# Gathering the first expert's features straight from x in a gMLP layer with sixteen experts on one Trainium2 core

## The chip, the cores and the metric

The kernel runs on one core of one Trainium2 chip. The metric is the device time of one execution in microseconds. Three runs of the kernel before took 1212.89, 1213.0 and 1215.32 us, median 1213.0. The profile comes from a further execution, which took 1215.39 us.

The engines are named as in the profile: PE is TensorE's matmul, PEld its weight load, DVE is VectorE, ACT is ScalarE, POOL is GpSimd, SP is SyncE, whose queue (SPq) issues nearly all DMAs. L1268 is line 1268 of the kernel.

## The reference

256 tokens of width 2048 go through one layer. First a gMLP mixer: h + (u * spatially gated v) @ w_out, where u and v are the halves of gelu(rmsnorm(h) @ w_in). Then a mixture of sixteen experts, of which each token uses two:

```
probs = softmax(xf @ router_w)                     # xf = rmsnorm(h), 256 x 2048; 16 experts
sel = (probs + router_b).reshape(n, 4, 4)          # four groups of four experts
group_score = sum(top_k(sel, 2)); grp = argmax(group_score)
idx = the two best experts of that group           # both experts of a token are in one group
gw = probs[idx] / sum(probs[idx])
hid = silu(xblk @ w_gate[e]) * (xblk @ w_up[e])    # 2048 -> 1024, for the rows of expert e
out = out + gw * (hid @ w_down[e])                 # 1024 -> 2048
```

The result is rmsnorm(h + out). All is float32. An expert's three matrices are 8 MB each, some 400 MB for all sixteen, and every one is read once from memory.

## The kernel before

**Mixer.** Up to about 287 us the kernel computes the mixer. It is not touched.

**Items.** The experts' work is cut into items: one expert with up to 64 of its tokens, so at least sixteen items and more where an expert has over 64 tokens. For one item TensorE needs the chosen tokens' features with the feature on the partitions (`xg_a` and `xg_b`, 16 blocks of 128 features x 64 tokens). `gate_or_up` multiplies them with the gate and up matrices in eight units of 2 MB (units 0 to 7, L1268), and four more units (8 to 11, L1338) multiply the hidden values with the down matrix. A row of float32 operands 64 wide fills half the array's columns, so two such products run side by side.

**Weights.** SyncE issues the loads in a fixed order (L389 to L468). Eleven buffers of 2 MB are filled with the first expert's weights while mixer and routing still run. After that each buffer is loaded again when TensorE has used it up: SyncE waits on `first_rows_used`, which TensorE raises after half of unit 0 (L410, a 1 MB load), on `step_done` 1 (the second 1 MB), 2, 3 and so on, one count for each unit. `step_done` 3 comes after unit 2.

**Routing.** After the mixer TensorE computes the logits into bank 1. VectorE reduces the maximum (L843), ScalarE takes the exponential with an accumulated sum, once for each block of 128 tokens (L606), VectorE makes `sel` (L850), compares experts and groups, and writes `assigned` (L874). TensorE turns that into each token's rank within its expert (bank 2) and each expert's count (bank 3). VectorE writes `rank_of` (L881) and from column 0 of it `pick` for the first item (L884): a matrix of tokens x 64 places that holds the token's rms factor where the rank equals the place. Products with `ident` (`keep_warm`, L1018) fill TensorE's waits.

**First item.** A gather is a product with `pick`. Before, `gather_half` (L1207) makes rows: `pick` is the stationary operand and x the moving one, 64 chosen tokens x 512 features for each half. ScalarE copies each half out of its bank (L609, L611), TensorE transposes the rows in four strips for each half (L1215), and VectorE multiplies by the gain into `xg_a` (`take_features`, L900). Then unit 0 starts. The other eight feature blocks (`xg_b`) come from `gather(1)` after unit 1 (L1222), a copy on VectorE (L957), transposes after unit 2 (L1231) and a multiplication (L894). Later items go that way for both halves, one item ahead of their use, and are not touched.

**Where the number of items is read.** TensorE reads it into a register (L1257) after the first gather, ahead of item 0; the loop over items that needs it begins at item 14.

**End.** The last item's down products are ordered by output columns (`last_down`, units 8 to 11, L1350). After units 8 and 9 ScalarE copies half the result to `y`, and TensorE scatters it back to the tokens (`scatter_first_half`, L1366): n = 0, 1, 2 ahead of unit 10 and n = 3 behind it, then unit 11, the second half's scatters (L1381) and the final norm. Scatters 0 and 2 read partitions 0 to 63 of `back` and `y`, and 1 and 3 partitions 64 to 127. Scatter 3 writes the bank of scatter 0 and so waits for `acc_added`.

Of the kernel before, what the change touches and what calls it, by code (L numbers as in the profile page):

```python
# [15 lines left out]
def hybrid_trunk_kernel(nc, x_in, norm_mix_g, norm_ffn_g, final_g, a_w_in, a_v_gain, a_w_s, a_b_s,  # L16
# [6 lines left out]
    P = 128  # L23
# [31 lines left out]
    with ExitStack() as ctx:  # L55
        def sb(name, shape, dt=f32, at=ctx):
            return at.enter_context(nc.sbuf_tensor(name, shape, dt))

        def sem(name):
            return ctx.enter_context(nc.semaphore(name))  # L60
# [15 lines left out]
        x_row = y[:, 0, :]  # L76
        squares = y[:, :, :].rearrange("p a c -> p (a c)")
        xg_a = sb("xg_a", [P, KD // 2, TOK])
        rwg = xg_a[:, :, :].rearrange("p k t -> p (k t)").rearrange("p (k e) -> p k e", k=KD)
# [105 lines left out]
        first_rows_used = sem("first_rows_used")  # L185
        first_rows_gathered = sem("first_rows_gathered")
        first_rows_ready = sem("first_rows_ready")
        first_rows_transposed = sem("first_rows_transposed")
        first_features_ready = sem("first_features_ready")
# [298 lines left out]
        def _(pool):  # L488
# [24 lines left out]
                                    pattern=[[1, P]], channel_multiplier=-1).then_inc(consts_ready, 1)  # L513
            nc.gpsimd.tensor_copy(tok_of[:, :], tok_i[:, :]).then_inc(consts_ready, 1)
            nc.gpsimd.tensor_copy(e_idx[:, 0, :], e_i[:, :]).then_inc(consts_ready, 1)

# [9 lines left out]
        def _(act):  # L526
# [77 lines left out]
            act.wait_ge(shift_ready, 1)  # L604
            for b in range(NB):
                nc.scalar.activation(expd[:, b, :], bank[1][:, b * E:(b + 1) * E], ACT.Exp, scale=rinv[:, 4 + b:5 + b],  # L606
                                     bias=red[:, b, 1:2], accum_out=red[:, b, 2:3]).then_inc(exp_done, 1)
            act.wait_ge(first_rows_gathered, 1)
            nc.scalar.copy(x_row[0:TOK, :], bank[6][0:TOK, :]).then_inc(first_rows_ready, 1)  # L609
            act.wait_ge(gathered, 1)  # L610
            nc.scalar.copy(x_row[TOK:P, :], bank[5][TOK:P, :]).then_inc(row_a_ready, 1)  # L611
            act.wait_ge(count_ready, 1)
# [63 lines left out]
        def _(dve):  # L676
# [155 lines left out]
            for b in range(NB):  # L832
# [5 lines left out]
            dve.wait_ge(rinv_ready, 3)  # L838
            dve.wait_ge(consts_ready, 8)


            dve.wait_ge(logits_done, 1)
            link(V.tensor_reduce(red[:, :, 0:1], bank[1][:, 0:NB * E].rearrange("p (b e) -> p b e", b=NB), AX.X,  # L843
                                 ALU.max))
            V.scalar_tensor_tensor(out=red[:, :, 1], in0=red[:, :, 0], scalar=-1.0, in1=rinv[:, 4:6],
                                   op0=ALU.mult, op1=ALU.mult).then_inc(shift_ready, 1)
            dve.wait_ge(exp_done, NB)
            link(V.reciprocal(red[:, :, 3:4], red[:, :, 2:3]))
            for b in range(NB):
                V.scalar_tensor_tensor(out=sel[:, b * GROUPS:(b + 1) * GROUPS, :].rearrange("p g k -> p (g k)"),  # L850
                                       in0=expd[:, b, :], scalar=red[:, b, 3:4], in1=rb[:, 0, :],
                                       op0=ALU.mult, op1=ALU.add).then_inc(chain, 1)
# [26 lines left out]

            dve.wait_ge(ranks_done, 1)  # L880
            link(V.tensor_scalar(rank_of[:, :, 0:E], bank[2][:, 0:NB * E].rearrange("p (b e) -> p b e", b=NB),  # L881
                                 -FAR, None, ALU.add))
            for b in range(NB):
                last = V.tensor_scalar(pick[:, b, :], tok_of[:, 0:TOK], rank_of[:, b, 0:1], rinv[:, 4 + b:5 + b],  # L884
                                       ALU.is_equal, ALU.mult)
            last.then_inc(pick_ready, 1)

            def take_half(n, g):

                dve.wait_ge(row_transposed, 2 * n + (g + 1))  # L890

                dst = (xg_a, xg_b)[g][:, :, :].rearrange("p (h s) t -> p s h t", h=2)
                gain = row_gain[:, 8 * g:8 * g + 8].rearrange("p (h s) -> p s h", h=2)
                V.tensor_tensor(dst, bank[6 + g][:, :].rearrange("p (s h t) -> p s h t", s=4, h=2),  # L894
                                gain.unsqueeze(3).to_broadcast([P, 4, 2, TOK]), ALU.mult).then_inc(xg_ready, 1)


            def take_features(h):
# [7 lines left out]
            for n in range(2, SEQ // TOK):  # L906
                link(V.scalar_tensor_tensor(out=extra[:, 0, :], in0=count, scalar=n * TOK + 0.5,
                                            in1=extra[:, 0, :], op0=ALU.is_gt, op1=ALU.add))
            link(V.tensor_tensor_scan(upto[:, 0, :], ones_row[:, :], extra[:, 0, :], 0.0, ALU.mult, ALU.add))
            V.tensor_scalar(before_last[:, :], upto[:, 0, E - 1:E], E - 2.0, None, ALU.add).then_inc(count_ready, 1)  # L910

            link(V.tensor_tensor(wsel[:, :, :], expd[:, :, :], assigned[:, :, :], ALU.mult))
            link(V.tensor_reduce(red[:, :, 4:5], wsel[:, :, :], AX.X, ALU.add))
            link(V.reciprocal(red[:, :, 5:6], red[:, :, 4:5]))
            link(V.tensor_tensor(weight_of[:, :, 0:E], wsel[:, :, :], red[:, :, 5:6].to_broadcast([P, NB, E]),
                                 ALU.mult))
            dve.wait_ge(first_rows_transposed, 1)
            take_features(0)
            dve.wait_ge(row_transposed, 1)
            take_features(1)  # L920
            link(V.tensor_tensor(start[:, 0, :], upto[:, 0, :], extra[:, 0, :], ALU.subtract))
# [31 lines left out]
            def take_second_row(n):  # L953

                dve.wait_ge(gathered, n * 2 + 2)
                dve.wait_ge(row_transposed, n * 2 + 1)
                V.tensor_copy(x_row, bank[7][:, :]).then_inc(row_b_ready, 1)  # L957
# [32 lines left out]

            take_second_row(0)
            take_half(0, 1)
            item(0, first=True)
# [16 lines left out]
        def _(pe):  # L1010
# [189 lines left out]
            def columns_of(cols, h):  # L1200

                return cols.rearrange("p (n h s) -> p n h s", h=2, s=4)[:, :, h, :]

            def gather_half(h):

                for b in range(NB):
                    last = T.matmul(bank[6 - h][h * TOK:(h + 1) * TOK, :], pick[:, b, :], columns_of(x[:, b, 0:PIECE], h),  # L1207
                                    start=(b == 0), stop=(b == NB - 1))
                return last

            def transpose_half(h):

                rows = slice(h * TOK, (h + 1) * TOK)
                for s in range(4):
                    last = T.transpose(bank[7 - h][:, s * TOK:(s + 1) * TOK], every(4, x_row[rows, :], s), ident[rows, rows])  # L1215
                return last
# [10 lines left out]
            def transpose_rows(n, jj):  # L1227

                pe.wait_ge((row_a_ready, row_b_ready)[jj], n + 1)
                for s in range(4):  # L1230
                    last = T.transpose(bank[6 + jj][:, s * P:(s + 1) * P], every(4, x_row, s), ident[:, :])  # L1231
                last.then_inc(row_transposed, 1)
# [15 lines left out]

            pe.wait_ge(pick_ready, 1)
            gather_half(0).then_inc(first_rows_gathered, 1)  # L1250
            gather_half(1).then_inc(gathered, 1)
            pe.wait_ge(first_rows_ready, 1)
            transpose_half(0).then_inc(first_rows_transposed, 1)
            pe.wait_ge(row_a_ready, 1)
            transpose_half(1).then_inc(row_transposed, 1)
            pe.wait_ge(count_ready, 1)
            last_item = pe.value_load(before_last[0:1, 0:1], min_val=E - 2, max_val=MAX_ITEMS - 2) + 1  # L1257

            def item(i, first=False, last=False):
# [26 lines left out]
                for unit in range(1, 4):  # L1286
                    if not first:
                        scatter((i - 1) * 8, (2 * unit - 2, 2 * unit - 1))
                    gate_or_up(unit)
                    if first and unit == 1:  # L1290
                        gather(1)
                    if first and unit == 2:
                        transpose_rows(0, 1)
                if not first:
# [62 lines left out]
            for i in range(1, PLAIN):  # L1357
                item(i)
            with pe.Fori(PLAIN, last_item) as i:
                item(i)  # L1360
# [10 lines left out]
            pe.wait_ge(y_ready, last_item + 1)  # L1371
            for n in range(3):
                scatter_first_half(n)
            last_down(last_item, GU + 2)
            pe.wait_ge(acc_added, last_item * 8 + 1)
            scatter_first_half(3)
# [29 lines left out]
```

## Time and profile before

| | us | share of the span |
|---|---|---|
| median of three runs | 1213.0 | |
| the profiled execution | 1215.39 | |
| its span, first to last instruction | 1213.3 | 100% |
| PE busy | 1149.5 | 95% |
| PEld busy | 524.5 | 43% |
| DVE busy | 372.2 | 31% |
| ACT busy | 110.3 | 9% |
| POOL busy | 6.6 | 1% |
| SyncE's DMA queue, 459.97 MB | | 91.1% of 16 engines |

The page's slices cut the span into 40 parts of 30.3 us:

```profile
PE   9999999999999999999989898989889898989996
PEclk9999999999999999999999999999999999999998
DMA  9956544598999999999999999999999999999995
GB/s 356 351 177 209 181 172 162 203 404 334 368 429 434 429 432 431 430 431 432 432 432 432 431 431 431 432 432 431 431 431 432 432 432 431 432 431 428 425 417 225
```

Each digit of PE and DMA is a busy share in tenths, PEclk is the clock that TensorE was granted in tenths of full speed, GB/s what the DMA engines moved. The mixer is slices 1 to 9, the routing falls in slices 10 and 11, and the experts' stage is the rest. A busy PE is not a PE at its peak, as the ends of matmuls are modelled.

### The profile page before, as it was taken

What the parts mean: (1) busy time and instruction counts of PE and PEld (TensorE: products, weight loads), DVE (VectorE), ACT (ScalarE), POOL (GpSimd) and SP (SyncE); (2) the same over time, 40 slices, a digit from 0 to 9 for tenths busy, and PEclk for the clock granted to TensorE, in tenths of its full rate; (3) what the DMA queues carried; (4) which work ended last, traced back from release to release, by engine and by line L of the source; (5) the groups of instructions that cost most, each with busy time, mean ns of one, the idle gap of its engine ahead of it and who ended that gap; (6) DMA issues with size and microseconds to landing.
All of it is one profiled execution on the core that took longest, in us unless ns stands there. A gap on an engine that the chain in (4) does not pass through costs nothing.

```text
span 1213.3 us, 12030 instructions
## 1 busy us (share of the span) xinstructions
PE 1149.5 (95%) x5203; PEld 524.5 (43%) x5203; DVE 372.2 (31%) x562; ACT 110.3 (9%) x187; POOL 6.6 (1%) x24
## 2 busy tenths in 40 slices
PE   9999999999999999999989898989889898989996
PEld 7888877887333333333323232323232333332321
DVE  7867788776122111111211111111111111111112
ACT  1303002012010000000000000000000100000003
POOL 0100000000000000000000000000000000000000
PEclk9999999999999999999999999999999999999998
DMA  9956544598999999999999999999999999999995
GB/s 356 351 177 209 181 172 162 203 404 334 368 429 434 429 432 431 430 431 432 432 432 432 431 431 431 432 432 431 431 431 432 432 432 431 432 431 428 425 417 225
DMA packets 36447, 460.70 MB, mean 380 GB/s; under 512 B 4376, under 2 KB 5936, under 8 KB 21680
## 3 DMA queue, kind: packets, MB, share of 16 engines
q1 hardware_dynamic: 36352, 459.97, 91.1%
q8 instruction: 41, 0.67, 0.2%
q14 instruction: 6, 0.05, 0.0%
q10 hardware_dynamic: 48, 0.01, 0.0%
HBM read 457.87 MB, written 2.10 MB: 379 GB/s over the span
## 4 chain that ended last, share of the span: by engine, by line
PE 64%; DMA 34%; DVE 1%; ACT 1%; issue 0%; ACTq 0%; SPq 0%; POOL 0%; POOLq 0%; DVEq 0%
PE bank L1268 23%; DMA blocks<-in_moe_w_gate 13%; DMA blocks<-in_moe_w_up 10%; PE bank L1338 9%; DMA late<-in_moe_w_up 5%; DMA blocks<-in_moe_w_down 4%; PE kept L1056 4%; PE kept L1058 4%; PE kept L1057 4%; PE bank L1056 3%; PE bank L1058 3%; PE bank L1057 3%; PE kept L1240 3%; PE kept L1222 2%; PE bank L1081 2%; DMA late<-in_moe_w_gate 2%
## 5 line engine op out<-in xcount | busy, mean ns | idle before, releaser
L1268 PE MATMUL bank<-blocks,xg_a 128*64 128x512 f32 x832 | 197.7, 619 | 21.7 <-DMA blocks<-in_moe_w_gate 20.2
L948 DVE TENSOR_TENSOR acc<-acc,kept 128x512 f32<-128x512 f32 x120 | 77.1, 684 | 453.2 <-PE kept L1240 453.2
L1338 PE MATMUL bank<-blocks,sil 128*64 128x512 f32 x800 | 176.4, 595 | 9.9 <-DMA blocks<-in_moe_w_down 9.9
L1268 PE MATMUL bank<-blocks,xg_b 128*64 128x512 f32 x752 | 166.5, 594 | 4.3 <-DMA blocks<-in_moe_w_up 2.9
L1268 PEld LDWEIGHTS bank<-blocks,xg_a 128*64 128x64 f32 x832 | 59.9, 141 | 153.2 <-issue 144.6
L705 DVE TENSOR_TENSOR w_lo<-blocks,w_hi 128x1024 fp32r<-128x1024 f32 x96 | 118.5, 1234 | 3.2
L1338 PEld LDWEIGHTS bank<-blocks,sil 128*64 128x64 f32 x800 | 55.7, 137 | 121.1 <-issue 102.5
L1268 PEld LDWEIGHTS bank<-blocks,xg_b 128*64 128x64 f32 x752 | 52.5, 137 | 115.6 <-issue 101.2
L975 DVE TENSOR_TENSOR sil<-sil,bank 128x512 f32<-128x512 f32 x16 | 11.0, 687 | 250.5 <-PE bank L1268 250.5
L698 DVE CAST w_hi<-blocks 128x1024 fp32r<-128x1024 f32 x96 | 66.6, 694 | 57.4 <-PE kept L1058 30.4
L1240 PE MATMUL kept<-y,back 64*128 64x512 f32 x240 | 67.7, 641 | 0.0
L1268 PE MATMUL bank<-late,xg_b 128*64 128x512 f32 x272 | 60.4, 595 | 2.2 <-DMA late<-in_moe_w_gate 1.8
L1222 PE MATMUL kept<-x,pick 128*64 128x512 f32 x248 | 59.3, 598 | 0.0
L1268 PE MATMUL bank<-late,xg_a 128*64 128x512 f32 x192 | 45.2, 614 | 5.6 <-DMA late<-in_moe_w_gate 5.3
L617 ACT ACTIVATE sil<-bank 128x512 f32<-128x512 f32 x16 | 9.6, 597 | 431.6 <-PE bank L1268 431.6
L1240 PEld LDWEIGHTS kept<-y,back 64*128 64x128 f32 x240 | 18.1, 184 | 48.7 <-issue 48.7
L1056 PE MATMUL kept<-w_hi,act_second 128*128 128x512 f32 x96 | 38.3, 399 | 0.0
L1056 PE MATMUL kept<-w_hi,act_first 128*128 128x512 f32 x96 | 38.2, 397 | 0.0
L1056 PE MATMUL bank<-w_hi,act_second 128*128 128x512 f32 x96 | 37.7, 393 | 0.1
L1268 PEld LDWEIGHTS bank<-late,xg_b 128*64 128x64 f32 x272 | 18.9, 137 | 42.9 <-issue 36.0
L1058 PE MATMUL kept<-w_hi,act_second 128*128 128x512 f32 x96 | 37.4, 390 | 0.0
L1058 PE MATMUL kept<-w_hi,act_first 128*128 128x512 f32 x96 | 37.4, 390 | 0.0
(211 smaller groups left out, 932.4 us busy)
## 6 DMA issues: line engine op xcount, KB each, us to landing
blocks<-in_moe_w_down SPq DMA_DIRECT2D x21, 4096.0 KB, 39.7
blocks<-in_moe_w_up SPq DMA_DIRECT2D x20, 4096.0 KB, 40.0
blocks<-in_moe_w_gate SPq DMA_DIRECT2D x19, 4096.0 KB, 40.2
blocks<-in_a_w_in SPq DMA_DIRECT2D x31, 1024.0 KB, 6.1
late<-in_moe_w_gate SPq DMA_DIRECT2D x6, 4096.0 KB, 33.3
late<-in_moe_w_up SPq DMA_DIRECT2D x6, 4096.0 KB, 40.4
blocks<-in_moe_w_gate SPq DMA_DIRECT2D x11, 2048.0 KB, 13.0
blocks<-in_moe_w_down SPq DMA_DIRECT2D x11, 2048.0 KB, 12.8
```

Of the source, the lines that this page charges most:

```text
L698: V.tensor_copy(w_hi[:, k % 2, :], raw).then_inc(hi_split, 1)
L705: V.tensor_tensor(w_lo[:, k % 2, :], raw, w_hi[:, k % 2, :].bitcast(f32), ALU.subtract)\
L948: V.tensor_tensor(acc[:, b, cols], acc[:, b, cols], bank[5 + j % 3][:, :], ALU.add)\
L975: V.tensor_tensor(hid[:, :], sil[:, :], bank[1][:, :], ALU.mult).then_inc(hid_ready, 1)
L1056: T.matmul(dst, hi, wh, start=(k == 0), stop=False)
L1057: T.matmul(dst, hi, wl, start=False, stop=False)
L1058: last = T.matmul(dst, lo, wh, start=False, stop=(k == KD - 1))
L1081: last = T.matmul(bank[2 * c + b][:, :], left(k)[:, 0, b * P:(b + 1) * P], right[:, k % 2, c * BANK:(c + 1) * BANK], start=(k == 0 and lef ...
L1222: last = T.matmul(bank[6 + jj][h * TOK:(h + 1) * TOK, :], pick[:, b, :], columns_of(x[:, b, jj * PIECE:(jj + 1) * PIECE], h), start=(b == ...
L1240: T.matmul(bank[5 + j % 3][:, :], back[h * TOK:(h + 1) * TOK, b * P:(b + 1) * P], y[h * TOK:(h + 1) * TOK, jj, :], start=True, stop=True). ...
L1268: ins = T.matmul(bank[unit // 2 % 2][c * TOK:(c + 1) * TOK, :], xg(unit // 4 * 8 + unit % 2 * 4 + s), weights[:, s * F + c * BANK:s * F + ...
L1338: ins = T.matmul(bank[2 + c // 2][at:at + TOK, :], hidden, weights[:, s * D + c * BANK:s * D + (c + 1) * BANK], start=(j == 0 and s == 0), ...
```

## The change

The first item's features are made as columns at once. A product with x as the stationary operand, taken at a stride of eight elements, and `pick` as the moving one, gives 128 features x 64 tokens. So the row copies and the transposes of the first item are gone, for both halves. `pick` is computed from the ranks in the bank, against place numbers raised by 1024 (`tok_far`, a constant made on GpSimd; the ranks in the bank are raised by that too). The exponential is taken once over both blocks, of (logit - maximum) x rms factor, and the experts are compared by exp + bias x sum, which is the softmax times its sum. TensorE's register load moves to the loop. At the end scatter 2 moves behind unit 10, beside scatter 3.

```diff
+        tok_far = sb("tok_far", [P, TOK])
+            nc.gpsimd.tensor_scalar(tok_far[:, :], tok_i[:, 0:TOK], 1.0, FAR, ALU.mult, ALU.add).then_inc(consts_ready, 1)
...
# ScalarE
             act.wait_ge(shift_ready, 1)
-            for b in range(NB):
-                nc.scalar.activation(expd[:, b, :], bank[1][:, b * E:(b + 1) * E], ACT.Exp, scale=rinv[:, 4 + b:5 + b],
-                                     bias=red[:, b, 1:2], accum_out=red[:, b, 2:3]).then_inc(exp_done, 1)
-            act.wait_ge(first_rows_gathered, 1)
-            nc.scalar.copy(x_row[0:TOK, :], bank[6][0:TOK, :]).then_inc(first_rows_ready, 1)
-            act.wait_ge(gathered, 1)
-            nc.scalar.copy(x_row[TOK:P, :], bank[5][TOK:P, :]).then_inc(row_a_ready, 1)
+            nc.scalar.activation(expd[:, :, :], expd[:, :, :], ACT.Exp).then_inc(exp_done, 1)
...
# VectorE
-            link(V.tensor_reduce(red[:, :, 0:1], bank[1][:, 0:NB * E].rearrange("p (b e) -> p b e", b=NB), AX.X,
-                                 ALU.max))
-            V.scalar_tensor_tensor(out=red[:, :, 1], in0=red[:, :, 0], scalar=-1.0, in1=rinv[:, 4:6],
-                                   op0=ALU.mult, op1=ALU.mult).then_inc(shift_ready, 1)
-            dve.wait_ge(exp_done, NB)
-            link(V.reciprocal(red[:, :, 3:4], red[:, :, 2:3]))
+            logits = bank[1][:, 0:NB * E].rearrange("p (b e) -> p b e", b=NB)
+            link(V.tensor_reduce(red[:, :, 0:1], logits, AX.X, ALU.max))
+            link(V.tensor_tensor(expd[:, :, :], logits, red[:, :, 0:1].to_broadcast([P, NB, E]), ALU.subtract))
+            V.tensor_tensor(expd[:, :, :], expd[:, :, :], rinv[:, 4:6].unsqueeze(2).to_broadcast([P, NB, E]), ALU.mult)             .then_inc(shift_ready, 1)
+            dve.wait_ge(exp_done, 1)
+            link(V.tensor_reduce(red[:, :, 2:3], expd[:, :, :], AX.X, ALU.add))
             for b in range(NB):
                 V.scalar_tensor_tensor(out=sel[:, b * GROUPS:(b + 1) * GROUPS, :].rearrange("p g k -> p (g k)"),
-                                       in0=expd[:, b, :], scalar=red[:, b, 3:4], in1=rb[:, 0, :],
+                                       in0=rb[:, 0, :], scalar=red[:, b, 2:3], in1=expd[:, b, :],
                                        op0=ALU.mult, op1=ALU.add).then_inc(chain, 1)
...
             dve.wait_ge(ranks_done, 1)
+            for b in range(NB):
+                last = V.tensor_scalar(pick[:, b, :], tok_far[:, :], bank[2][:, b * E:b * E + 1], rinv[:, 4 + b:5 + b],
+                                       ALU.is_equal, ALU.mult)
+            last.then_inc(pick_ready, 1)
             link(V.tensor_scalar(rank_of[:, :, 0:E], bank[2][:, 0:NB * E].rearrange("p (b e) -> p b e", b=NB),
                                  -FAR, None, ALU.add))
-            for b in range(NB):
-                last = V.tensor_scalar(pick[:, b, :], tok_of[:, 0:TOK], rank_of[:, b, 0:1], rinv[:, 4 + b:5 + b],
-                                       ALU.is_equal, ALU.mult)
-            last.then_inc(pick_ready, 1)
...
+            def take_second_features():
+                dve.wait_ge(gathered, 2)
+                V.tensor_tensor(xg_b[:, :, :], bank[5][:, :].rearrange("p (s t) -> p s t", s=8),
+                                row_gain[:, 8:16].unsqueeze(2).to_broadcast([P, 8, TOK]), ALU.mult).then_inc(xg_ready, 1)
...
+            dve.wait_ge(first_half_gathered, 1)
+            take_features(0)
             link(V.tensor_tensor_scan(upto[:, 0, :], ones_row[:, :], extra[:, 0, :], 0.0, ALU.mult, ALU.add))
             V.tensor_scalar(before_last[:, :], upto[:, 0, E - 1:E], E - 2.0, None, ALU.add).then_inc(count_ready, 1)
+            dve.wait_ge(gathered, 1)
+            take_features(1)
...
-            dve.wait_ge(first_rows_transposed, 1)
-            take_features(0)
-            dve.wait_ge(row_transposed, 1)
-            take_features(1)
...
-            take_second_row(0)
-            take_half(0, 1)
+            take_second_features()
...
# TensorE
-            def gather_half(h):
...
-            def transpose_half(h):
...
+            def gather_features(dst, jj, steps):
+                for n, s in enumerate(steps):
+                    for b in range(NB):
+                        last = T.matmul(dst[:, n * TOK:(n + 1) * TOK], every(8, x[:, b, jj * PIECE:(jj + 1) * PIECE], s),
+                                        pick[:, b, :], start=(b == 0), stop=(b == NB - 1))
                 return last
...
             pe.wait_ge(pick_ready, 1)
-            gather_half(0).then_inc(first_rows_gathered, 1)
-            gather_half(1).then_inc(gathered, 1)
-            pe.wait_ge(first_rows_ready, 1)
-            transpose_half(0).then_inc(first_rows_transposed, 1)
-            pe.wait_ge(row_a_ready, 1)
-            transpose_half(1).then_inc(row_transposed, 1)
-            pe.wait_ge(count_ready, 1)
-            last_item = pe.value_load(before_last[0:1, 0:1], min_val=E - 2, max_val=MAX_ITEMS - 2) + 1
-
+            gather_features(bank[7], 0, range(4)).then_inc(first_half_gathered, 1)
+            gather_features(bank[6], 0, range(4, 8)).then_inc(gathered, 1)
...
                     gate_or_up(unit)
                     if first and unit == 1:
-                        gather(1)
-                    if first and unit == 2:
-                        transpose_rows(0, 1)
+                        gather_features(bank[5], 1, range(8)).then_inc(gathered, 1)
...
             for i in range(1, PLAIN):
                 item(i)
+            pe.wait_ge(count_ready, 1)
+            last_item = pe.value_load(before_last[0:1, 0:1], min_val=E - 2, max_val=MAX_ITEMS - 2) + 1
...
             pe.wait_ge(y_ready, last_item + 1)
-            for n in range(3):
-                scatter_first_half(n)
+            scatter_first_half(0)
+            scatter_first_half(1)
             last_down(last_item, GU + 2)
+            scatter_first_half(2)
             pe.wait_ge(acc_added, last_item * 8 + 1)
             scatter_first_half(3)
             last_down(last_item, GU + 3)
```

## Rows read from the trace of the kernel before

**Rows 1.** Windows: stretch, length, engines' busy us (instructions), TensorE clock, DMA share, GB/s.

```profile
303.50:304.00 0.50, 0.50 (x4) 0.10 (x2) 0.47 (x2) 0.00 (x0) 0.00 (x0) 0.50 0.17 66
306.50:307.00 0.50, 0.50 (x6) 0.24 (x4) 0.45 (x2) 0.00 (x0) 0.00 (x0) 1.00 0.97 410
720.00:740.00 20.00, 15.90 (x74) 5.05 (x70) 0.12 (x1) 1.07 (x2) 0.00 (x0) 1.00 1.00 430
```

**Rows 2.** Timeline of SyncE's queue: start us, us, line, load issued, count.

```profile
290.59 0.43 SPq L379 DMA_DIRECT2D acc<-in_moe_w_down  x1
304.21 0.33 SPq L411 DMA_DIRECT2D blocks<-in_moe_w_gate  x1
306.67 0.33 SPq L413 DMA_DIRECT2D blocks<-in_moe_w_gate  x1
310.10 0.33 SPq L379 DMA_DIRECT2D blocks<-in_moe_w_gate  x1
315.25 0.33 SPq L379 DMA_DIRECT2D blocks<-in_moe_w_down  x1
```

**Rows 3.** DMA issues around 290.6, 304 to 310, 310.1, 315.3, 282.6: count, size, us to landing.

```profile
acc<-in_moe_w_down SPq DMA_DIRECT2D x1, 2048.0 KB, 15.3
...
blocks<-in_moe_w_gate SPq DMA_DIRECT2D x2, 1024.0 KB, 7.7
...
blocks<-in_moe_w_gate SPq DMA_DIRECT2D x1, 2048.0 KB, 9.6
...
blocks<-in_moe_w_down SPq DMA_DIRECT2D x1, 2048.0 KB, 9.6
...
blocks<-in_moe_w_up SPq DMA_DIRECT2D x1, 2048.0 KB, 7.2
```

**Rows 4.** Timeline of the routing, 290 to 297 us: start, us, engine, line, operation.

```profile
291.90 0.36 ACT L606 ACTIVATE expd<-bank,red,rinv 128x16 f32<-128x16 f32 x1
...
292.94 0.38 DVE L850 SCALAR_TENSOR_TENSOR sel<-expd,red,rb 128x16 f32<-128x16 f32 x2
...
295.99 0.97 PEld L1018 LDWEIGHTS kept<-ident 128*128 128x128 f32 x8
...
296.27 0.19 DVE L881 TENSOR_SCALAR rank_of<-bank 128x32 f32<-128x32 f32 x1 [0.42 <-PE bank L1197]
296.50 0.54 DVE L884 TENSOR_SCALAR pick<-tok_of,rank_of,rinv 128x64 f32<-128x64 f32 x2
```

**Rows 5.** Chain of waits, 296 to 345 us: start, us, engine, line, instructions.

```profile
301.28 8.78 PE bank L1268 x32
310.07 1.72 PE kept L1222 x8
...
315.22 0.68 PE kept L1231 x4
...
328.58 6.87 PE bank L1268 x32
```

**Rows 6.** Chain of waits (two pieces); groups by line and form: mean ns.

```profile
76.23 0.87 PE bank L1110 x8
286.28 2.01 PE kept L1042 x16
...
L1042 PEld LDWEIGHTS kept<-ident,x 128*128 128x128 f32 x32 | 4.3, 209 | 0.2
```

**Rows 7.** Chain of waits: one pair of scatters in the main stage; the end.

```profile
356.75 1.06 PE kept L1240 x4
...
1191.66 1.98 PE bank L1366 x6
...
1197.23 1.05 PE bank L1366 x2
```

**Rows 8.** The loads of units 8 to 10, 1150 to 1200 us; the last one's landing.

```profile
L465 SPq DMA_DIRECT2D blocks<-in_moe_w_down x2: 11003/13938/16872, 1142.8 to 1154.1; - x2
...
blocks<-in_moe_w_down SPq DMA_DIRECT2D x1, 2048.0 KB, 38.3
```

More of the change, by code:

```diff
@@ L185, in hybrid_trunk_kernel @@
         first_rows_used = sem("first_rows_used")
-        first_rows_gathered = sem("first_rows_gathered")
-        first_rows_ready = sem("first_rows_ready")
-        first_rows_transposed = sem("first_rows_transposed")
+        first_half_gathered = sem("first_half_gathered")
         first_features_ready = sem("first_features_ready")
@@ L838, in _ @@
             dve.wait_ge(rinv_ready, 3)
-            dve.wait_ge(consts_ready, 8)
+            dve.wait_ge(consts_ready, 9)
             dve.wait_ge(logits_done, 1)
-            link(V.tensor_reduce(red[:, :, 0:1], bank[1][:, 0:NB * E].rearrange("p (b e) -> p b e", b=NB), AX.X,
-                                 ALU.max))
-            V.scalar_tensor_tensor(out=red[:, :, 1], in0=red[:, :, 0], scalar=-1.0, in1=rinv[:, 4:6],
-                                   op0=ALU.mult, op1=ALU.mult).then_inc(shift_ready, 1)
-            dve.wait_ge(exp_done, NB)
-            link(V.reciprocal(red[:, :, 3:4], red[:, :, 2:3]))
+            logits = bank[1][:, 0:NB * E].rearrange("p (b e) -> p b e", b=NB)
[4 more added lines that the diff above has]
+            link(V.tensor_reduce(red[:, :, 2:3], expd[:, :, :], AX.X, ALU.add))
             for b in range(NB):
                 V.scalar_tensor_tensor(out=sel[:, b * GROUPS:(b + 1) * GROUPS, :].rearrange("p g k -> p (g k)"),
-                                       in0=expd[:, b, :], scalar=red[:, b, 3:4], in1=rb[:, 0, :],
+                                       in0=rb[:, 0, :], scalar=red[:, b, 2:3], in1=expd[:, b, :],
                                        op0=ALU.mult, op1=ALU.add).then_inc(chain, 1)
@@ L880, in _ @@
             dve.wait_ge(ranks_done, 1)
+            for b in range(NB):
+                last = V.tensor_scalar(pick[:, b, :], tok_far[:, :], bank[2][:, b * E:b * E + 1], rinv[:, 4 + b:5 + b],
+                                       ALU.is_equal, ALU.mult)
+            last.then_inc(pick_ready, 1)
             link(V.tensor_scalar(rank_of[:, :, 0:E], bank[2][:, 0:NB * E].rearrange("p (b e) -> p b e", b=NB),
                                  -FAR, None, ALU.add))
-            for b in range(NB):
-                last = V.tensor_scalar(pick[:, b, :], tok_of[:, 0:TOK], rank_of[:, b, 0:1], rinv[:, 4 + b:5 + b],
-                                       ALU.is_equal, ALU.mult)
-            last.then_inc(pick_ready, 1)
             def take_half(n, g):
-                dve.wait_ge(row_transposed, 2 * n + (g + 1))
+                dve.wait_ge(row_transposed, 2 * n + (g - 1))
                 dst = (xg_a, xg_b)[g][:, :, :].rearrange("p (h s) t -> p s h t", h=2)
@@ L955, in take_second_row @@
                 dve.wait_ge(gathered, n * 2 + 2)
-                dve.wait_ge(row_transposed, n * 2 + 1)
+                dve.wait_ge(row_transposed, n * 2 - 1)
                 V.tensor_copy(x_row, bank[7][:, :]).then_inc(row_b_ready, 1)
@@ L1202, in columns_of @@
                 return cols.rearrange("p (n h s) -> p n h s", h=2, s=4)[:, :, h, :]
-            def gather_half(h):
[L1206 to L1209, printed above, removed]
-            def transpose_half(h):
-                rows = slice(h * TOK, (h + 1) * TOK)
-                for s in range(4):
-                    last = T.transpose(bank[7 - h][:, s * TOK:(s + 1) * TOK], every(4, x_row[rows, :], s), ident[rows, rows])
+            def gather_features(dst, jj, steps):
[3 more added lines that the diff above has]
+                                        pick[:, b, :], start=(b == 0), stop=(b == NB - 1))
                 return last
@@ L1227, in transpose_rows @@
             def transpose_rows(n, jj):
-                pe.wait_ge((row_a_ready, row_b_ready)[jj], n + 1)
+                pe.wait_ge((row_a_ready, row_b_ready)[jj], n)
                 for s in range(4):
```

## The prediction, made before the changed kernel was run

> **What bounds the kernel now.** I read the page's slices first, then windows of 20 and of 0.5 us, the SyncE queue, the chain of waits, and last the timeline around the routing. In the long expert stage the sixteen DMA engines are full: from 720 to 740 us they move 430 GB/s at a share of 1.00, while TensorE is busy 15.90 us of the 20 [rows 1]. That is 4.86 us for each 2 MB load, and TensorE waits for weights. So the end of the kernel is (time at which the weight stream was started) + (its bytes at that rate) + (a tail after the last loads). A microsecond counts only where the stream stands still, or in the tail.
>
> The stream stands still once: during the routing. The buffers are full, the last load of the first expert is issued at 290.59 [rows 2] and lands 15.3 us later [rows 3], at 305.9; the rate falls to 66 GB/s at 303.5 [rows 1]. The next load waits for the first two steps of the first expert's product on TensorE and is issued at 304.21, the next three at 306.67, 310.10 and 315.25, each after a unit of products [rows 2]. They land 7.7, 7.7, 9.6 and 9.6 us after issue [rows 3], so at 311.9, 314.4, 319.7 and 324.85: spacings of 6.0 us for the first 1 MB (2.43 us of bytes), then 2.5, 5.3 and 5.15. I call these issues T0 to T3. So I ask of each edit what it does to T0 and T3.
>
> One more thing stands in these rows: TensorE's granted clock is 0.50 (1.2 GHz) at 303.5 and 1.00 (2.4 GHz) again at 306.5 [rows 1]. Before it fell TensorE had waited for two row copies and done short transposes. Units 0 and 1 of the first expert took 8.78 us in it; the same 32 instructions take 6.87 at 328.58 [rows 5].
>
> **The change part by part.**
>
> *One exponential.* Before: exp starts at 291.90 and sel at 292.94 [rows 4], with two activations, two accumulator reads and a reciprocal between. After: one vector operation more ahead of the exp, some 0.2 us (a 128x32 operation takes 0.19 [rows 4]); one activation of 0.36; one sum of 0.19 with two hand-overs. sel starts at about 292.1 + 0.36 + 0.05 + 0.22 = 292.73, 0.2 us earlier. Bounds: 0 to 0.4.
>
> *Ranks compared in the bank.* pick no longer waits for rank_of: it starts at 296.27 instead of 296.50 [rows 4], 0.23 us. A scalar operand in the bank is in no row; I take it at nothing, at most the 0.19 of a whole operation that reads the bank. rank_of moves behind pick and is wanted much later. One operation more on GpSimd is done long before 290 us.
>
> Both give 0.43, but eight warming instructions stand on TensorE between the rank product and the gather (0.97 us, until 296.96 [rows 4]). They move by the 0.2 alone, so the gather starts at about 296.8 and not at 297.09: 0.3 us.
>
> *First gather.* Removed: two gathers that share the array, two ScalarE copies, eight transposes and the pauses between, all up to 301.28, where unit 0 starts [rows 5]. Added: 16 products of 64 columns. An f32 product is two instructions (four products stand as x8 [rows 5]), so 32, each with its own 128-column weight load from x at a stride of eight. The 64 columns are short, so I price by the load. Nearest rows: 16 transposes whose loads have a stride of four take 2.01 us, 0.126 each; 8 with contiguous loads 0.87, 0.109 each; and a load at a stride of four lasts 209 ns by itself if nothing overlapped [rows 6]. I take 0.126, the nearest in stride and overlapping as these would; ends 0.109 and 0.209. 32 x 0.126 = 4.0, so unit 0 starts at 300.85, only 0.45 earlier. The multiplications by the gain (VectorE) of the first half lie beside the second half's 2 us, as they need only the first; the second half's lie beside unit 0. On VectorE the scan, the counts and the tables stand behind these waits and end perhaps 1 us later; the next to need them is the second feature half, which now waits for the gather at 311.7 anyhow.
>
> By the Trainium skill (Advanced Engine Details and Errata, SBUF Cachelines) SBUF has lines of 16 bytes and an access pattern with a new line for each element pays a penalty. A stride of four f32 is already a new line each, and the trace agrees in kind with 0.126 against 0.109; a stride of eight no run here shows. By the rule with no further penalty the sum is mine; with a further one it is rival B.
>
> *Clock.* With the pauses and transposes gone, products of the plain kind run from the warming on. I expect units 0 and 1 at 2.4 GHz: 6.87 instead of 8.78, 1.9 us. If that cover is gone, rival D.
>
> So T0 = 300.85 + 1.72 + 0.05 = 302.6 (1.6 earlier), T1 = 304.35, T2 = 307.75 (2.35 earlier).
>
> *Second gather.* Before, between units 1 and 2, 1.72 us, and 0.68 of transposes after unit 2 [rows 5]; after, 32 instructions again: 4.0 us, 2.3 more. T3 = 307.72 + 4.0 + 3.43 + 0.05 = 315.2, as before. What the front won is spent here; all later steps come 0.7 earlier for want of the transposes.
>
> *The stream.* T0 lands at 302.6 + 7.7 = 310.3, T1 2.5 later, T2 5.3 later at 318.1. T3 by the same spacing lands at 323.25. Is it issued early enough? A 2 MB load issued into a still stream took 7.2 us, and T2 and T3 themselves 9.6 [rows 3]: 322.4 to 324.8. I take 323.25, which lies between: 1.6 us earlier than 324.85; ends 2.4 and 0.
>
> *TensorE's register load* (number of items) moves from the first item to the loop, where TensorE waits for weights: nothing, and a few tenths if not covered there.
>
> *End pairs.* Before: three scatters 1.98 us, later one 1.05 [rows 7]. Two scatters whose sources are the two halves of the partitions run side by side: a pair takes 1.06 in the main stage [rows 7]. After: two pairs, 2.12, against 3.03: 0.9 us, on the path, since TensorE runs to the end. Unit 10 would start at 1191.66 + 1.06 = 1192.7; its weights were issued at 1154.1 and landed 38.3 later, 1192.4 [rows 8]. They are there, by 0.3 us; if not, up to 0.9 is lost.
>
> **Sum** against the profiled execution's own 1215.39 us: -1.6 - 0.9 = 1212.9. That execution lies 2.4 above the median of 1213.0 and beside the slower of the three runs (1212.89, 1213.0, 1215.32). The 1.9 us of half clock is my reading of most of the difference, so against the median I forecast no change that can be told: 0.2%, 2.4 us, is about what a measurement here can tell.
>
> **The rivals.**
>
> *A, the forecast*: 1212.9, own range 1211.5 to 1214.5.
>
> *B, strided loads cost more* (slower). Place: the 64 load-and-product pairs. At 209 ns each gather costs 2.7 more, T3 is 320.5 and lands at 327.7 to 330.1, 2.9 to 5.3 after the old 324.85; less the tail's 0.9, 1217.4 to 1219.8. It decides from about 0.16 us each. For: TensorE has no products with strided f32 weights in this trace, and the transposes' loads rise from 0.109 to 0.126 with a smaller stride. Against: four and eight alike touch a new line per element.
>
> *C, ordinary runs of before have no half clock at all.* Then before has T0 at 301.28 + 1.77 = 303.05 and T3 at 313.35; its third load lands at 303.05 + 7.7 + 2.5 + 5.3 + 5.15 = 323.7, only 0.45 behind the new one, and 1213.0 - 0.45 - 0.9 = 1211.7. For: two of three runs at 1213. Against: the longer second gather then holds T3 back by 1.9, and may eat the 0.45 and more.
>
> *D, the clock falls all the same*, as the short products leave the array waiting for loads. Units 0 and 1, or unit 2 after the second gather, cost 1.9 more: T3 = 317.1, landing 324.3 to 326.7, time 1213.9 to 1216.3, middle 1215.1. For: it fell here before. Against: it fell with pauses, which are gone.
>
> **How the numbers follow.** A 0.45, B 0.22, C 0.20, D 0.13. Faster by over 0.2% (below 1210.6): 0.06 from C and 0.02 from A, if loads cost 0.109 and the tail gives all: 0.08. Slower (above 1215.4): all of B, 0.05 of D, 0.01 of A: 0.28. Within: 0.64. Predicted is A's 1212.9. The low end is C with loads at 0.109 (T0 0.55 earlier) and the other 0.2 of the exponential's bound, 1210.9; the high end takes in the lower part of B, 1217.8, and leaves its upper part and a little of C out.
>
> **What would show it.** Right: unit 0 of the first expert at about 300.9; 32 gather instructions in about 4.0 us, twice; granted clock 1.00 from 302 to 306; T0 near 302.6 and T3 near 315.2; two pairs of about 1.06 at the end with no wait for unit 10. Wrong: a gather much over 4.5 us (B), the clock at 0.50 in or after a gather (D), T3's load landing after 324.8, or unit 10 waiting for its load.

## The result: 1225.15 us, 11.5 us slower

| | before | after |
|---|---|---|
| median of 4 runs each | 1213.66 us | 1225.15 us |
| lowest to highest | 1212.89 to 1215.32 | 1223.56 to 1225.5 |
| ratio, 95% interval | | 1.009, 1.0078 to 1.0102 |
| profiled execution, span | 1215.39, 1213.3 | 1225.2, 1223.1 |

The forecast was 1212.9 in a range from 1210.9 to 1217.8. The time lies outside the range, on its slower side.

**The first expert.** The chain of waits of the changed kernel (start us, us, engine, what and line, instructions) answers to [rows 5]:

```profile
296.06 0.99 PE kept L1017 x8
297.05 7.61 PE kept L1207 x32
304.65 9.51 PE bank L1254 x32
314.16 7.80 PE kept L1207 x32
321.97 16.25 PE bank L1254 x64
```

Both gathers stand on the path as 32 instructions at 0.24 us each, where 0.126 was forecast. Units 0 and 1 take 9.51 us where 6.87 was forecast, and the 64 instructions behind the second gather 16.25 (two pairs of units at 6.87 would be 13.7). SyncE's queue shows what that does to the loads (start, us, line, load), against [rows 2]:

```profile
290.74 0.43 SPq L378 DMA_DIRECT2D acc<-in_moe_w_down  x1
308.31 0.33 SPq L410 DMA_DIRECT2D blocks<-in_moe_w_gate  x1
310.77 0.33 SPq L412 DMA_DIRECT2D blocks<-in_moe_w_gate  x1
314.21 0.33 SPq L378 DMA_DIRECT2D blocks<-in_moe_w_gate  x1
327.96 0.33 SPq L378 DMA_DIRECT2D blocks<-in_moe_w_down  x1
```

T0 is 308.31 (forecast 302.6), T3 327.96 (forecast 315.2). The DMA view of the changed kernel from 306 to 330 us (load, count, size, us from issue to landing) stands against [rows 3]:

```profile
blocks<-in_moe_w_gate SPq DMA_DIRECT2D x2, 1024.0 KB, 5.0
blocks<-in_moe_w_gate SPq DMA_DIRECT2D x1, 2048.0 KB, 7.7
blocks<-in_moe_w_down SPq DMA_DIRECT2D x1, 2048.0 KB, 7.3
```

T3's load lands at 327.96 + 7.3 = 335.26, 10.4 us after the old 324.85. Windows of the changed kernel (stretch, length, busy us of PE, PEld, DVE, ACT and POOL with counts, TensorE's clock, DMA share, GB/s) show both causes beside each other:

```profile
301.00:301.50 0.50, 0.50 (x4) 0.50 (x3) 0.47 (x3) 0.00 (x0) 0.00 (x0) 1.00 0.92 393
303.00:303.50 0.50, 0.50 (x4) 0.50 (x4) 0.00 (x0) 0.50 (x1) 0.00 (x0) 0.50 1.08 459
306.00:306.50 0.50, 0.50 (x4) 0.15 (x2) 0.43 (x3) 0.00 (x0) 0.00 (x0) 0.50 0.00 0
322.00:322.50 0.50, 0.50 (x2) 0.19 (x4) 0.50 (x1) 0.00 (x0) 0.00 (x0) 0.50 0.00 0
328.00:328.50 0.50, 0.50 (x4) 0.14 (x2) 0.00 (x0) 0.00 (x0) 0.00 (x0) 1.00 0.00 0
```

In the gather (297.05 to 304.65) PEld, the weight load, fills the first two windows whole. At 301 the clock is still 1.00 (2.4 GHz), at 303 it is 0.50 (1.2 GHz): it falls inside the gather and not behind it. By the granted clock of the windows from 302 to 310 and from 319 to 327 us it stays down for 6.8 us each time, so units 0 and 1, and later unit 2, start in it. Behind each gather the stream stands at 0 GB/s. [rows 1] had its low point at 66 GB/s, and one fall of the clock.

**The price itself.** Groups by line and form, 284 to 342 us (busy us, mean ns of one):

```profile
L1207 PEld LDWEIGHTS kept<-pick,x 128*128 128x128 f32 x64 | 15.4, 334 | 0.8 <-issue 0.8
...
L1041 PEld LDWEIGHTS kept<-ident,x 128*128 128x128 f32 x16 | 2.2, 208 | 0.1
```

The last line is the transposes at a stride of four from which I took the price [rows 6]. A product's load, of the same size and type, lasts 334 ns; neighbouring loads overlap, so one instruction costs 0.24 us. The same groups for 298 to 302.5 us, at 2.4 GHz, and for 303 to 304.2 us, at 1.2 GHz:

```profile
L1207 PEld LDWEIGHTS kept<-pick,x 128*128 128x128 f32 x21 | 5.1, 335 | 0.0
```

```profile
L1207 PEld LDWEIGHTS kept<-pick,x 128*128 128x128 f32 x7 | 1.8, 335 | 0.0
```

The load at a stride of eight takes the same time at either clock, so its price is not the clock's doing.

**The routing** (timeline: start, us, engine, line, operation), against [rows 4]:

```profile
292.23 0.23 ACT L605 ACTIVATE expd<-expd 128x32 f32<-128x32 f32 x1 [0.18 <-DVE expd L840]
...
292.71 0.38 DVE L844 SCALAR_TENSOR_TENSOR sel<-rb,red,expd 128x16 f32<-128x16 f32 x2
...
296.17 0.54 DVE L876 TENSOR_SCALAR pick<-tok_far,bank,rinv 128x64 f32<-128x64 f32 x2 [0.55 <-PE bank L1196]
...
296.78 7.69 PEld L1207 LDWEIGHTS kept<-pick,x 128*128 128x128 f32 x32
```

sel starts at 292.71 (forecast 292.73) and the gather at 296.78 (forecast 296.8). `pick` with its scalar in the bank still takes 0.54 for two, as in [rows 4]. **The end**, in the chain, against [rows 7] and [rows 8]:

```profile
1154.80 43.11 DMA blocks<-in_moe_w_down
...
1202.29 1.13 PE bank L1352 x4
1203.42 3.58 PE bank L1334 x16
1207.01 1.06 PE bank L1352 x4
```

The pairs take 1.13 and 1.06, together 2.19 against 3.03, and unit 10 follows the first at once. But the load ahead of them, of the last item's second down unit, lands only at 1154.80 + 43.11 = 1197.91, so the late stream still sets the end.

**Where the time is decided.** Windows of 60 us, each from the issue of acc's load (the last one before the standstill), first before, then after:

```profile
290.59:350.59 60.00, 58.54 (x296) 25.73 (x298) 17.35 (x63) 7.21 (x13) 0.00 (x0) 0.97 0.98 398
```

```profile
290.74:350.74 60.00, 59.58 (x275) 33.87 (x276) 14.88 (x58) 4.75 (x8) 0.00 (x0) 0.89 0.78 317
```

At the full 430 GB/s [rows 1] these 60 us cost nothing. At 398 they lose 60 x 32 / 430 = 4.5 us, at 317 15.8. That is 11.3 more; with 0.15 of later issue and 0.85 gained at the end, 10.6, against 9.8 between the two profiled executions. TensorE is busier after than before. The table at the end of the experiments has this sum for every kernel.

### The profile page after: what moved, and what is told of

Read it like the earlier page. It is cut to its first block, busy times and chain, and to the rows that moved or that the text cites. A ratio compares the mean times of both kernels' runs of the same rounds, so it can differ in the third digit from the quotient of the medians.

```text
span 1223.1 us, 12097 instructions
## 1 busy us (share of the span) xinstructions
PE 1165.3 (95%) x5239; PEld 538.8 (44%) x5239; DVE 371.8 (30%) x562; ACT 108.7 (9%) x182; POOL 7.7 (1%) x25
## 4 chain that ended last, share of the span: by engine, by line
PE 65%; DMA 33%; DVE 1%; ACT 0%; issue 0%; ACTq 0%; SPq 0%; POOL 0%; POOLq 0%; DVEq 0%
PE bank L1254 25%; DMA blocks<-in_moe_w_gate 16%; PE bank L1322 7%; DMA late<-in_moe_w_up 5%; DMA late<-in_moe_w_gate 5%; PE kept L1055 4%; PE kept L1057 4%; PE kept L1056 4%; PE kept L1233 4%; DMA blocks<-in_moe_w_down 4%; DMA blocks<-in_moe_w_up 3%; PE bank L1055 3%; PE bank L1056 3%; PE bank L1057 3%; PE kept L1215 2%; PE bank L1080 2%
## 5 line engine op out<-in xcount | busy, mean ns | idle before, releaser
L1254 PE MATMUL bank<-blocks,xg_a 128*64 128x512 f32 x832 | 203.3, 634 | 19.6 <-DMA blocks<-in_moe_w_gate 18.9
## 6 DMA issues: line engine op xcount, KB each, us to landing
blocks<-in_moe_w_down SPq DMA_DIRECT2D x11, 2048.0 KB, 12.4
```

The source lines that it names most:

```text
L1254: ins = T.matmul(bank[unit // 2 % 2][c * TOK:(c + 1) * TOK, :], xg(unit // 4 * 8 + unit % 2 * 4 + s), weights[:, s * F + c * BANK:s * F + ...
```

## Experiments

My theory after the result: the strided weight load of a product sets the gather's price, and the clock falls on top of it. Rivals: the number of instructions sets the price, whatever the stride; or the loss lies in the clock. Then, how the price goes with the stride. "Against" is the median of the kernel before, run beside it, and the two numbers behind a ratio are its 95% interval.

**Rows back.** All edits but the gather; the first item's row copies and transposes return.

```diff
-            gather_features(bank[7], 0, range(4)).then_inc(first_half_gathered, 1)
-            gather_features(bank[6], 0, range(4, 8)).then_inc(gathered, 1)
+            gather_half(0).then_inc(first_rows_gathered, 1)
+            gather_half(1).then_inc(gathered, 1)
...
-                        gather_features(bank[5], 1, range(8)).then_inc(gathered, 1)
+                        gather(1)
```

> The changed kernel with the first item's gather by rows put back for both halves; one exponential, ranks compared in the bank, the register load in the loop and the end pairs stay. Theory G (the gathers by columns are the whole loss): the loss of 11.5 us goes, and what the other edits give stays: 0.85 us at the end, and up to 0.3 us at the start of the gather; 1212 to 1213 us. Rival S (the other edits lose too, by a scalar read in the bank or by the late register load): 1214 us or more.

Measured: 1212.33 (11 runs) against 1214.23, ratio 0.9984, 0.9975 to 0.9993. The whole loss is the gathers', and this version beats both kernels: against it gathering by columns costs 11.5 + 1.9 = 13.4 us. The chain of this kernel:

```profile
297.46 1.87 PE kept L1207 x7
299.33 0.02 issue
299.36 0.59 ACT y L609
299.94 0.04 issue
299.99 1.30 PE kept L1215 x8
301.28 7.07 PE bank L1265 x32
```

The copy and the transposes that the change removed are here: 3.8 us from gather to unit 0, half of the columns' 7.6.

**Contiguous columns.** Same instructions, other features (so the features are not the reference's).

```diff
-                        last = T.matmul(dst[...], every(8, x[:, b, jj * PIECE:(jj + 1) * PIECE], s),
+                        last = T.matmul(dst[...], x[:, b, jj * PIECE + s * P:jj * PIECE + (s + 1) * P],
```

> The changed kernel with the columns of x taken contiguously instead of at a stride of eight (leaves the features of the first item in another order than its weights). Theory L (the price is the stride of the weight load): 32 gather instructions in about 3.7 us instead of 7.6, clock at 1.00 after them, third load (after unit 2) issued at about 314.5, whole time 1211 to 1214 us. Rival P (a 128-column f32 load with a short product costs 0.24 us whatever the stride): 7.6 us again and 1225 us.

Measured: 1213.77 (11) against 1214.23, 0.9994, 0.9985 to 1.0003. The chain, and the group of the loads:

```profile
297.66 3.52 PE kept L1207 x32
301.18 7.02 PE bank L1254 x32
308.19 3.71 PE kept L1207 x32
311.91 13.88 PE bank L1254 x64
```

```profile
L1207 PEld LDWEIGHTS kept<-pick,x 128*128 128x128 f32 x64 | 7.3, 192 | 0.8 <-issue 0.8
```

0.110 us each, and the units at 7.02 and 13.88, the clock at 1.00. T3 is 315.53; I had forecast 315.2 for the change. The number of instructions is not the price: it is the same here.

**Strides of 4, 2 and 16** (again other features), one line changed as above: `every(4, ...)`, `every(2, ...)` over neighbouring blocks, `every(16, ...)` over the whole of x.

> The changed kernel with a stride of four (again another order of features). Theory L1 (every element on a new 16-byte line costs the same): as at eight, 0.24 us each, 7.6 us for 32, 1225 us. Theory L2 (the price grows with the stride in bytes; four is what the transposes of the kernel before do in 0.126 us): about 0.13 us each, 4.1 us for 32, 1213 to 1215 us. Rival P: 0.24 us also here and with contiguous columns.

> The changed kernel with a stride of two (other order of features). Measured so far per gather instruction: 0.110 us contiguous, 0.233 at four, 0.24 at eight. Theory N (price by how many 16-byte lines a load touches: 32 contiguous, 64 at two, 128 from four on): between, some 0.15 us, 4.8 us for 32. Rival U (any step other than one element is slow): 0.23 us, 7.5 us.

> The changed kernel with a stride of sixteen over all 2048 columns (other order of features). Theory N: a line for each element, as at four and eight, 0.24 us, 7.7 us for 32. Rival (the price goes on growing with the distance): 0.3 us or more, over 9.5 us.

Measured: stride 4, 1224.83 (4) against 1214.23, 1.0088, 1.0072 to 1.0103; stride 2, one run, 1213.27 against 1214.72; stride 16, one run, 1223.0 against 1214.72. The first gather in the three chains, in this order:

```profile
297.01 7.46 PE kept L1207 x32
```

```profile
296.85 3.71 PE kept L1207 x32
```

```profile
296.75 6.95 PE kept L1207 x32
```

Per instruction: 0.110 at stride 1, 0.116 at 2, 0.233 at 4, 0.238 at 8, 0.217 at 16. It is one step, between 2 and 4, and nothing grows beyond it. With f32, two elements share 16 bytes at a stride of 2, and one stands alone at 4. By the Trainium skill (Advanced Engine Details and Errata, SBUF Cachelines) at least two hits on a 16-byte line are needed, and a different line per access pays; these five numbers agree. Both values expected for stride 2, 0.15 and 0.23, missed. The clock fell in both gathers at 4 and 16, and in neither at 1 and 2.

**Twice the moving columns.** The moving operand is both blocks of `pick`, 128 columns for 64, so the first item's features come out wrong; the loads are those of the change.

```diff
-                        last = T.matmul(dst[:, n * TOK:(n + 1) * TOK], every(8, x[:, b, jj * PIECE:(jj + 1) * PIECE], s),
-                                        pick[:, b, :], start=(b == 0), stop=(b == NB - 1))
+                        last = T.matmul(dst[:, n % 4 * P:(n % 4 + 1) * P], every(8, x[:, b, jj * PIECE:(jj + 1) * PIECE], s),
+                                        pick[:, :, :].rearrange("p b t -> p (b t)"), start=(b == 0), stop=(b == NB - 1))
```

> The changed kernel with 128 moving columns in each gather product instead of 64 (both blocks' pick side by side; the features of the first item then come out wrong). Loads are as before. Theory K (the clock fell because the array was fed too little during the gathers): the gathers keep 0.24 us each as the load hides the longer product, the clock stays at 1.00 behind them, the first four units lose their 5.2 us of half clock, and the time falls by about 4 to 5 us to 1220 to 1221 us. Rival W (the clock falls with strided loads as such, or the product is the price): clock at 0.50 again or gathers longer than 7.8 us, 1225 us or more.

Measured: 1220.87 (4) against 1214.23, 1.0059, 1.0043 to 1.0075. Chain, and a window behind each gather:

```profile
297.06 7.61 PE kept L1207 x32
304.67 7.02 PE bank L1254 x32
311.69 7.80 PE kept L1207 x32
319.49 13.88 PE bank L1254 x64
```

```profile
305.00:306.00 1.00, 1.00 (x8) 0.35 (x6) 0.86 (x6) 0.00 (x0) 0.00 (x0) 1.00 0.04 16
321.00:322.00 1.00, 1.00 (x6) 0.29 (x4) 0.18 (x1) 0.00 (x0) 0.00 (x0) 1.00 0.00 0
```

The gathers take 7.61 and 7.80, the same to the digit as in the changed kernel, so they wait for loads and not for columns. The clock stays at 1.00 in them and behind them. That splits the loss: 11.5 - 6.6 = 4.9 us is the clock's, and 6.6 + 0.5 = 7.1 us separates these loads from contiguous ones. The clock alone does not explain the loss.

**Transposes at stride eight.** One transpose in place of a product's two instructions, with the same pattern; the tokens are not picked. One run.

```diff
-                        last = T.matmul(dst[...], every(8, x[:, b, jj * PIECE:(jj + 1) * PIECE], s),
-                                        pick[:, b, :], start=(b == 0), stop=(b == NB - 1))
+                        last = T.transpose(dst[...], every(8, x[:, b, jj * PIECE:(jj + 1) * PIECE], s), ident[:, :])
```

> The changed kernel with each gather product replaced by one transpose of the same 128 columns of x at a stride of eight (leaves out the choice of tokens; features wrong). 16 instructions for a gather instead of 32. Theory T (a transpose's weight load reads strided data faster than a product's, so its row was no measure): about 0.13 us each, 2.0 us for 16. Rival (stride eight is slow for any load): about 0.24 us each, 3.9 us.

Measured: 1211.55 against 1214.08. Chain, and the group of the loads:

```profile
298.60 1.75 PE kept L1207 x16
...
307.37 1.98 PE kept L1207 x16
```

```profile
L1207 PEld LDWEIGHTS kept<-ident,x 128*128 128x128 f32 x32 | 3.7, 190 | 0.8 <-issue 0.8
```

0.109 and 0.124 each, at the very pattern that costs a product's load 0.24. So the stride alone doesn't set the price; the kind of instruction does with it. The width of the moving operand is not the difference: the products with 128 moving columns took 0.238. Why a transpose's load is spared no run here tells.

**First half by columns, second by rows.** Before's second half returns.

```diff
-                        gather_features(bank[5], 1, range(8)).then_inc(gathered, 1)
+                        gather(1)
+                    if first and unit == 2:
+                        transpose_rows(0, 1)
```

> The changed kernel with the second half of the first item's features by rows as before; the first half by columns at a stride of eight. Theory A (the second gather holds the stream through the load issued after unit 2): that load comes 6 us earlier for the gather and 2.5 for the clock behind it, and the time falls from 1225 to about 1217. Rival F (the first gather alone starves the stream for good): 1222 us or more.

Measured: 1216.86 (10) against 1214.08, 1.0026, 1.0016 to 1.0035. Against before the first gather seems to cost 2.8 of the 11.5 us, but the other edits' gain is in that number: against the version with rows back it costs 2.8 + 1.9 = 4.7, and the second 11.5 - 2.8 = 8.7, of the 13.4. In the changed kernel's windows of 1 us the first gather runs beside a stream that still moves 360 to 459 GB/s up to 304 us and stands near 0 from 305 to 309; behind the second it stands near 0 from 321 to 328.

**End pairs alone**, on the kernel before.

```diff
-            for n in range(3):
-                scatter_first_half(n)
+            scatter_first_half(0)
+            scatter_first_half(1)
             last_down(last_item, GU + 2)
+            scatter_first_half(2)
```

> The kernel before with the end pairs alone. Theory E (a pair of scatters on the two halves of the partitions costs 1.06 us, and unit 10's weights are there): four scatters in 2.2 us instead of 3.0, 0.85 us off the chain after unit 9, ratio about 0.9993. Rival (unit 10 waits for its load): less than 0.3 us.

Measured: 1212.76 (11) against 1214.08, 0.9992, 0.9982 to 1.0001. In its chain the pairs take 1.13 and 1.06, 2.19 for 3.03: the forecast 0.9 is there, though the interval just reaches no change. Its front is before's own, and in this execution it ran at clock 1.00, with T3 at 313.81 (315.25 in before's profile). So the half clock of [rows 1] is not in every execution of that code. The version with rows back gained 1.9 in all; how much beyond these pairs is the routing's, and how much comes from half clocks in before's executions, these runs do not separate.

**Contiguous first half.** The first half's columns are contiguous, with the weights of units 0 to 3 loaded in the matching order and the gain by a third vector load; two strips are gathered inside unit 0, and the second half goes by rows.

```diff
+            act.dma_start(vec_raw[KD + HEADS:2 * KD + HEADS, :], norm_ffn_g[0]...).then_inc(vecs_loaded, 16)
...
+                        last = T.matmul(dst[...], x[:, b, jj * PIECE + s * P:jj * PIECE + (s + 1) * P],
...
+            gather_features(bank[6], 0, range(4, 6))
```

> A version meant to beat both: first half of the first item by contiguous columns, in the order to which its weights are loaded (units 0 to 3 of the first expert with rows of 128 features side by side); its last two strips gathered in the middle of unit 0, behind the point that frees the first buffer; second half by rows as before; the other edits kept. From contiguous loads at 0.11 us: unit 0 starts at about 299.5, first load of the second expert issued at about 301.3 to 301.8, 1.4 us before the version with rows; 1211 to 1212 us, ratio 0.997 to 0.998. Rival (the stream's last load before it, landing at 306, decides): no better than the version with rows, 0.9984.

Measured: 1214.79 (11) against 1214.08, 1.0002, 0.9992 to 1.0011. The 1211 to 1212 us that I expected did not come. Its chain begins with the load that I added:

```profile
1.86 3.83 DMA blocks<-in_norm_ffn_g
```

The mixer's products start at 9.67 us in that chain, the latest of all the kernels, and acc's load is issued at 292.59, 1.45 after that of the version with rows back. But the run with transposes, which has no such load, issued it at 292.29, so how much of the 1.45 the added load costs is not shown. T0 follows it in 10.85 us for 12.10, but T1 to T3 in 13.75, 17.18 and 22.33, where they took 13.82, 17.25 and 22.40: a sooner T0 alone won 3 GB/s, 0.4 us.

**All kernels by one sum.** Rate in the 60 us from the issue of acc's load; lost = 60 x (430 - rate) / 430; the last column is the profiled execution's time less issue and loss.

| kernel | issue | GB/s | lost | time | rest |
|---|---|---|---|---|---|
| before | 290.59 | 398 | 4.47 | 1215.39 | 920.3 |
| after | 290.74 | 317 | 15.77 | 1225.20 | 918.7 |
| rows back | 291.14 | 413 | 2.37 | 1212.33 | 918.8 |
| contiguous | 291.34 | 411 | 2.65 | 1214.17 | 920.2 |
| stride 4 | 290.69 | 321 | 15.21 | 1226.48 | 920.6 |
| 128 moving columns | 290.75 | 351 | 11.02 | 1220.55 | 918.8 |
| end pairs alone | 290.76 | 408 | 3.07 | 1212.21 | 918.4 |
| first half columns | 290.74 | 377 | 7.40 | 1216.71 | 918.6 |
| transposes | 292.29 | 424 | 0.84 | 1211.55 | 918.4 |
| contiguous first half | 292.59 | 416 | 1.95 | 1214.27 | 919.7 |
| stride 2 | 290.54 | 407 | 3.21 | 1213.27 | 919.5 |
| stride 16 | 290.44 | 336 | 13.12 | 1223.00 | 919.4 |

The losses spread over 15 us, the rest over 2.2. From the landing of the load that the last chain waits for (1197.91 after) to the end it is 26.9 to 27.3 us in all kernels but before (28.1, the longer tail), so the spread lies ahead of that landing. The stretch behind the 60 us runs at 430 or 431 GB/s in each kernel. One GB/s over 800 us would be 1.9 us, but kernels at either rate have rests from 918.4 or 918.6 to over 920, so the rate does not sort them, and the cause of the spread stays open. So does most of the 1.4 us by which the contiguous version's median stands above that with rows back: this sum has 0.5 of it.

## Why the prediction was wrong

- **What bounds the kernel: held.** Weights bound it, and its end follows from the standstill. With the measured landing of T3's load in my own sum, 1215.39 + 10.4 - 0.85 = 1224.9, against 1225.2.
- **The exponential and the ranks: held**, at the gather's start of 296.8. The activation took 0.23 and not 0.36.
- **Price of a gather instruction: this step failed.** I took 0.126 from the transposes of [rows 6], and 0.209 as the upper end. Measured: 0.238 and 0.244, so 3.6 and 3.8 us more than the forecast 4.0. The row was near in stride, size and type, but of another kind of instruction, and the run with transposes shows that kind to be cheap at a stride of eight too. There the first gather's transposes took 0.109, as the contiguous ones of [rows 6], so that 0.126 against 0.109 was the penalty of a new line is not borne out. The 209 ns was no upper bound either: it was that kind's own load. I read the penalty of a new line as already in the 0.126; it was not.
- **Clock: this step failed too.** I argued that it had fallen with pauses. It fell inside gathers without a pause in them, twice: units 0 and 1 took 9.51 for 6.87, the stretch behind the second gather 16.25 for 13.88.
- **T3:** 3.6 + 2.6 + 3.8 + 2.4 = 12.4 of the 12.8 us by which it was late.
- **The rivals.** B and D named both mechanisms, but B was priced at 2.7 us a gather (measured 3.6 and 3.8), D at one fall, and each as if the other didn't happen. Both came true, and with 64 moving columns the slow loads brought the clock's fall with them; contiguous loads did not, nor did the slow ones with 128. Together they lie where no case of mine was.
- **Landing times: mis-sized.** I gave T0's load 7.7 us; the two loads of 1 MB took 5.0. Against a lone 2 MB, which took 7.3, the 9.6 of T2 and T3 [rows 3] hold some 2.3 us of queueing, by my reading. It changed nothing here.
- **The tail: held.** 0.84 gained, and unit 10 didn't wait.
- **C**, that before's ordinary runs have no half clock: one execution of the same front had none.

## What to carry to other kernels

Price a TensorE load by a row of the same kind of instruction and the same stride; where there is none, put the upper end well above the nearest row and ask whether two rivals cause each other. Where a stream of weights is the bound, count the bytes that it moves in the stretch around the standstill, and ask when each buffer is given back: fewer engines on the path is no gain if the one left takes longer. Where columns are wanted, gather rows and transpose, which beat both contiguous versions here (1212.33 against 1213.77 and 1214.79).

## What the hardware showed that I had not expected

- An f32 product's load of 128 columns: 0.110 us contiguous, 0.116 at a stride of two, 0.22 to 0.24 at four, eight and sixteen; at eight the load lasts 335 ns at 2.4 GHz and at 1.2 GHz alike. A transpose's at eight: 0.109 to 0.124.
- Inside each gather of 32 products whose loads took 0.22 to 0.24 us with 64 moving columns, the granted clock fell to 1.2 GHz and stayed there for 6.8 us (3.4 in the second gather at a stride of sixteen); with 128 moving columns in the same time it stayed at 2.4 GHz.
- Two scatters from opposite halves of the partitions: 1.06 to 1.13 us a pair at the end too.
